# Decoder block on one core: three more pairs of projections in seven-product form, shorter head turns, two score buffers, reordered second half of the out-projection

## The diff under test

`PLAIN` holds only head 3, so 15 pairs instead of 12 go through the seven products, and a turn of heads 0 to 2 has 8 units instead of 12. The order of two units and the weight slots of the `gc` and `cb` tiles change. The places of turned probabilities, values and merges in the lists are later in short turns. Scores have two buffers, and the exponent is written into the score buffer, one column to the left. In the out-projection's second half VectorE's list and the places of mean, variance and spread change. GpSimd makes the third weight difference of the first pair one step earlier.

```diff
-PLAIN = (0, 1, 2, 3)
+PLAIN = (3,)
...
-    UNITS += [(_i, 0), (_i + 1, 0), (_i, 1), (_i + 1, 1)]
+    UNITS += [(_i, 0), (_i + 1, 0)] + ([(_i + 1, 1), (_i, 1)] if _k in PLAIN else [(_i, 1), (_i + 1, 1)])
...
+SAME_SLOTS = HEAD_TILES.index((PLAIN[0], "gc", 1))
+def head_slot(t):
+    return (t + 1) % 2 if t < SAME_SLOTS else t % 2
+def before_in_slot(t):
+    return t - 2 if t < SAME_SLOTS or t >= SAME_SLOTS + 2 else 2 * SAME_SLOTS - 1 - t
...
-[(block_at(b, 14, 11), "turn", b) ...] + [(block_at(b, 20, 15), "values", b) ...]            # PE
+[(block_at(b, 14, 12.5), "turn", b) ...] + [(block_at(b, 20, 20.4), "values", b) ...]
-    [(block_at(b, 15.2, 12.1), "turn", b) ...], [(block_at(b, 21.2, 16.1), "values", b) ...]  # ACT
+    [(block_at(b, 15.2, 13.6), "turn", b) ...], [(block_at(b, 21.2, 21.5), "values", b) ...]
-    [(LAST_TURN + 14 + 4 * m, "mix_first", m) for m in range(6)],
+    [(LAST_TURN + 24.3 + 3 * m, "mix_first", m) for m in range(6)],
-    [(block_at(b, 16.2, 13), "turn", b) ...], [(block_at(b, 22.2, 17.2), "values", b) ...]    # DVE
+    [(block_at(b, 16.2, 16.3), "turn", b) ...], [(block_at(b, 22.2, 25.5), "values", b) ...]
-    [(out_end(DT - 1) + 0.4 + 0.1 * m, "x_second", m) for m in range(1, DT)])
+    [(out_end(DT - 1) + 0.4 + 0.1 * m, "x_second", m) for m in range(1, 3)])
-    [(block_at(NB * k + 3, 25, 20), "merge_first", k) ...], [(block_at(NB * k + 7, 25.5, 20.5), "merge_second", k) ...]
+    [(block_at(NB * k + 3, 25, 28), "merge_first", k) ...], [(block_at(NB * k + 7, 25.5, 28.5), "merge_second", k) ...]
...
-            exps = sb(st, "exps", [P, G * 2 * P + 1])
+            sc_even = sb(st, "sc_even", [P, G, 2 * P + 2])
-            sc = sb(st, "sc", [P, G, 2 * P + 1])
+            sc = sb(st, "sc", [P, G, 2 * P + 2])
+        def sc_of(b):
+            return sc if b % 2 else sc_even
...
                 low(FIRST_HIGH)
                 low(SECOND_SUM)
+                if c == 0:
+                    third()
                 low(SECOND_LOW)
-                pool.tensor_tensor(wide(block_raw(A21)), wide(block_raw(A11)), wide(block_raw(A21)),
-                                   ALU.subtract).then_inc(c_sum_s, 1)
+                if c:
+                    third()
...
-                    act.activation(prob_and_sink(g, lo), sc[:, g, lo:], ACT.Exp, ...)
+                    act.activation(sc_of(b)[:, g, lo:2 * P + 1], scores_and_sink(b, lo)[:, g], ACT.Exp, ...)
...
             out_high_part(13)
             root(0)
             ffn_high_part(0, out_s, DT)
+            norm_high(0, range(3))
             out_high_part(14)
             out_high_part(15)
-            norm_high(0, range(4))
+            norm_high(0, range(3, 6))
             ffn_high_part(1, out_s, DT)
-            norm_high(0, range(4, DT))
+            norm_high(0, range(6, DT))
...
-            for v in range(DT, OUT_TILES):
-                if v != OUT_TILES - 2:
-                    out_sum(v)
-                if v == DT + 1:
-                    dve.wait_ge(res_s, DT)
-                    centre(0)
-                if v == DT + 3:
-                    invert(0)
-                if v == DT + 4:
-                    normalise_half(0, range(4))
-                if v == DT + 5:
-                    normalise_half(0, range(4, DT), 6, lambda: out_sum(OUT_TILES - 2))
+            out_sum(DT)
+            dve.wait_ge(res_s, DT)
+            centre(0)
+            x_sum(1, 3)
+            out_sum(DT + 1)
+            x_sum(1, 4)
+            x_sum(1, 5)
+            out_sum(DT + 2)
+            invert(0)
+            x_sum(1, 6)
+            out_sum(DT + 3)
+            normalise_half(0, range(2))
+            x_sum(1, 7)
+            normalise_half(0, range(2, 3))
+            out_sum(DT + 4)
+            normalise_half(0, range(3, 6))
+            out_sum(DT + 5)
+            normalise_half(0, range(6, DT))
+            out_sum(DT + 6)
+            out_sum(DT + 7)
...
-                project_out(1, v, {DT + 1: {2: lambda: mean(0)}, DT + 3: {7: lambda: variance(0)},
-                                   DT + 4: {4: lambda: spread(0)}}.get(v, {}))
+                project_out(1, v, {DT: {7: lambda: mean(0)}, DT + 3: {0: lambda: variance(0), 5: lambda: spread(0)}}.get(v, {}))
```

More of the change, by code:

```diff
@@ L97 @@
 PRE = 4
+PREP = 9
 STEP = [12 if _k in PLAIN else 8 for _k in range(NKV)]
 TURN_AT = [sum(8 * n for n in STEP[:_k]) for _k in range(NKV)]
+SAME_SLOTS = HEAD_TILES.index((PLAIN[0], "gc", 1))
[3 more added lines that the diff above has]
+    return t - 2 if t < SAME_SLOTS or t >= SAME_SLOTS + 2 else 2 * SAME_SLOTS - 1 - t
 def kind_count(u):
@@ L133 @@
 BLOCKS = range(NKV * NB)
-PE_STEPS = sorted([(block_at(b, 0), "scores", b) for b in BLOCKS] + [(block_at(b, 14, 11), "turn", b) for b in BLOCKS]
-                  + [(block_at(b, 20, 15), "values", b) for b in BLOCKS])
+PE_STEPS = sorted([(block_at(b, 0), "scores", b) for b in BLOCKS] + [(block_at(b, 14, 12.5), "turn", b) for b in BLOCKS]
+                  + [(block_at(b, 20, 20.4), "values", b) for b in BLOCKS])
 ACT_STEPS = scheduled(
@@ L140 @@
     [(-40, "weight", 0), (-33, "weight", 1)],
-    [(unit_end(last_unit(t - 2)) + 0.2, "weight", t) for t in range(2, len(HEAD_TILES))],
+    [(unit_end(last_unit(before_in_slot(t))) + 0.2, "weight", t) for t in range(2, len(HEAD_TILES))],
     [(unit_end(last_unit(len(HEAD_TILES) - 2 + v)) + 0.2, "out_weight", v) for v in range(2)],
@@ L144 @@
     [(block_at(b, 4.3), "exp", b) for b in BLOCKS],
-    [(block_at(b, 15.2, 12.1), "turn", b) for b in BLOCKS],
-    [(block_at(b, 21.2, 16.1), "values", b) for b in BLOCKS],
+    [(block_at(b, 15.2, 13.6), "turn", b) for b in BLOCKS],
+    [(block_at(b, 21.2, 21.5), "values", b) for b in BLOCKS],
     [(-30 if k == 0 else block_at(NB * k - 6, 8.1), "keys", k) for k in range(NKV)],
     [(-31 if k == 0 else block_at(NB * k - 7, 8.1), "value_rows", k) for k in range(NKV)],
-    [(LAST_TURN + 14 + 4 * m, "mix_first", m) for m in range(6)],
+    [(LAST_TURN + 24.3 + 3 * m, "mix_first", m) for m in range(6)],
     [(LAST_TURN + 63.8, "mix_first", m) for m in (6, 7)],
@@ L159 @@
     [(block_at(b, 8.2, 7.5), "exp", b) for b in BLOCKS],
-    [(block_at(b, 16.2, 13), "turn", b) for b in BLOCKS],
-    [(block_at(b, 22.2, 17.2), "values", b) for b in BLOCKS],
+    [(block_at(b, 16.2, 16.3), "turn", b) for b in BLOCKS],
+    [(block_at(b, 22.2, 25.5), "values", b) for b in BLOCKS],
     [(-29 if k == 0 else block_at(NB * k - 6, 4.6, 4.1), "value_rows", k) for k in range(NKV)],
@@ L167 @@
     [(-27 if k == 0 else block_at(NB * k - 1, 8.5, 7.7), "sink", k) for k in range(NKV)],
-    [(LAST_TURN + 14.8 + 4 * m, "mix_first", m) for m in range(6)],
+    [(LAST_TURN + 25.3 + 3 * m, "mix_first", m) for m in range(6)],
     [(LAST_TURN + 64.6, "mix_first", m) for m in (6, 7)],
@@ L174 @@
     [(LAST_TURN + 107 + 0.1 * m, "mix_second", m) for m in range(2, 6)],
-    [(LAST_TURN + 113.2 + 0.1 * (m - 6), "mix_second", m) for m in (6, 7)],
+    [(LAST_TURN + 112 + 0.1 * (m - 6), "mix_second", m) for m in (6, 7)],
     [(out_end(DT - 2) + 0.4, "x_second", 0)],
-    [(out_end(DT - 1) + 0.4 + 0.1 * m, "x_second", m) for m in range(1, DT)])
+    [(out_end(DT - 1) + 0.4 + 0.1 * m, "x_second", m) for m in range(1, 3)])
 POOL_STEPS = scheduled(
     [(-39, "weight", 0), (-32, "weight", 1)],
-    [(unit_end(last_unit(t - 2)) + 1.5, "weight", t) for t in range(2, len(HEAD_TILES))],
+    [(unit_end(last_unit(before_in_slot(t))) + 1.5, "weight", t) for t in range(2, len(HEAD_TILES))],
     [(unit_end(last_unit(len(HEAD_TILES) - 2 + v)) + 1.5, "out_weight", v) for v in range(2)],
-    [(block_at(NB * k + 3, 25, 20), "merge_first", k) for k in range(NKV)],
-    [(block_at(NB * k + 7, 25.5, 20.5), "merge_second", k) for k in range(NKV)],
+    [(block_at(NB * k + 3, 25, 28), "merge_first", k) for k in range(NKV)],
+    [(block_at(NB * k + 7, 25.5, 28.5), "merge_second", k) for k in range(NKV)],
     [(out_end(v - 2) + 1.5, "out_weight", v) for v in range(2, DT)],
@@ L345, in bias_of, with scores_and_sink, prob_of @@
             return bias if k % 2 else bias_even
-        prob = exps[:, 0:G * 2 * P].rearrange("p (g k) -> p g k", g=G)
-        def prob_and_sink(g, lo):
-            return exps[:, g * 2 * P + lo:(g + 1) * 2 * P + 1]
+        def sc_of(b):
+            return sc if b % 2 else sc_even
+        def scores_and_sink(b, lo):
+            return sc_of(b)[:, :, lo + 1:]
+        def prob_of(b):
+            return sc_of(b)[:, :, 0:2 * P]
         scores_ps = ps[:, SCORE:SCORE + 2, :].rearrange("p b (g k) -> p (b g) k", k=2 * P)
@@ L676, in _, with low_part @@
                                pattern=[[1, 2 * P]], channel_multiplier=-1).then_inc(tables, 1)
-            def low_part(count, slot):
+            def low_part(count, slot, raw_slot=None):
                 pool.wait_ge(w_hi_s, count)
-                pool.tensor_tensor(w_lo[:, slot], raw[:, slot], fp(w_hi[:, slot]), ALU.subtract).then_inc(w_lo_s, 1)
```

(59 more changed lines are left out.)

## What the kernel has to compute

```python
proj = x @ w_in                       # (1024 x 1024) @ (1024 x 6656)
q, k, v, cb, cc, ch, g_conv, g_attn = split(proj)   # 16 query heads, 4 key/value heads of 64
y_conv = cb * causal_conv3(cc * ch, conv_w)          # per channel
# per block of 128 queries and the 256 keys before and in it, window 128:
s = q k^T / 8 + alibi, masked;  m = max(max(s), sink)
p = exp(s - m) / (sum(exp(s - m)) + exp(sink - m));  y_attn = p v
merged = sigmoid(g_conv) * y_conv + sigmoid(g_attn) * y_attn
x = layer_norm(ALPHA * x + merged @ w_out)
hid = silu(x @ w_gate) * (x @ w_up)                  # width 2816
out = layer_norm(ALPHA * x + hid @ w_down)
```

## The kernel as it stood

| | before |
|---|---|
| median of 3 runs | 1359.15 us (1354.24 to 1359.17) |
| profiled execution, time / span | 1358.13 / 1356.3 us |
| TensorE busy | 1340.0 us (99%), 6506 matmuls |
| VectorE busy | 848.1 us (63%) |
| GpSimd busy | 724.8 us (53%) |
| ScalarE busy | 528.0 us (39%) |
| mean granted TensorE clock | 0.996 |

### One profiled run, no edit

How to read it: one execution, slowest core, us unless ns; L and a number is a source line. 1 busy time by engine, 2 the same in 40 slices (tenths; PEclk the granted TensorE clock), 3 DMA queues, 4 the chain that set the end, 5 groups by cost and what they waited for, 6 DMA issues and landing times. The chain is left out here.

```text
span 1356.3 us, 18062 instructions
## 1 busy us (share of the span) xinstructions
PE 1340.0 (99%) x6506; PEld 1176.5 (87%) x6506; DVE 848.1 (63%) x1167; ACT 528.0 (39%) x973; POOL 724.8 (53%) x487
## 2 busy tenths in 40 slices
PE   9999999999999999999899999999999999999997
PEld 8888888888888888888788888888888888888886
DVE  5665555576867778787968754545546455464547
ACT  6422322336565565755345332232322313223143
POOL 5588788721222121336682775563756637566374
PEclk9999999999999999999999999999999999999999
DMA  6111222121111111112330221211212112111113
GB/s 187 48 55 55 62 63 63 51 59 48 32 34 45 47 32 32 47 48 78 109 93 1 70 71 47 71 54 39 70 46 70 53 40 70 46 59 58 47 55 125
DMA packets 128816, 80.58 MB, mean 59 GB/s; under 512 B 8816, under 2 KB 123504, under 8 KB 128752
## 3 DMA queue, kind: packets, MB, share of 16 engines
q1 hardware_dynamic: 128752, 79.73, 19.8%
HBM read 75.53 MB, written 4.19 MB: 59 GB/s over the span
## 5 line engine op out<-in xcount | busy, mean ns | idle before, releaser
L828 POOL TENSOR_TENSOR w_lo<-raw,w_hi 128x512 fp32r<-128x512 f32 x80 | 110.3, 1379 | 204.0 <-ACT w_hi L1201 204.0
L679 POOL TENSOR_TENSOR w_lo<-raw,w_hi 128x1024 fp32r<-128x1024 f32 x28 | 68.5, 2447 | 219.9 <-ACT w_hi L887 209.9
L1664 DVE TENSOR_TENSOR res<-res,ps 128x512 f32<-128x512 f32 x128 | 87.2, 687 | 59.8 <-PE ps L1835 59.8
L1833 PE MATMUL ps<-hid_hi,wd_hi 128*128 128x512 f32 x320 | 121.5, 380 | 0.1
L1834 PE MATMUL ps<-hid_lo,wd_hi 128*128 128x512 f32 x320 | 121.3, 379 | 0.0
L1835 PE MATMUL ps<-hid_hi,wd_lo 128*128 128x512 f32 x320 | 121.3, 379 | 0.0
L2127 PE MATMUL ps<-act_hi,w_hi 128*128 128x512 f32 x320 | 121.3, 379 | 0.0
L2128 PE MATMUL ps<-act_lo,w_hi 128*128 128x512 f32 x320 | 121.3, 379 | 0.0
L2129 PE MATMUL ps<-act_hi,w_lo 128*128 128x512 f32 x320 | 121.3, 379 | 0.0
L1833 PE MATMUL ps<-act_hi,w_hi 128*128 128x512 f32 x272 | 104.5, 384 | 0.0
L1834 PE MATMUL ps<-act_lo,w_hi 128*128 128x512 f32 x272 | 103.1, 379 | 0.0
(11 more groups left out here) (262 smaller groups left out, 3590.1 us busy)
## 6 DMA issues: line engine op xcount, KB each, us to landing
raw<-in_w_in SPq DMA_DIRECT2D x28, 512.0 KB, 3.8
raw<-in_w_in SPq DMA_DIRECT2D x48, 256.0 KB, 3.0
raw<-in_w_gate SPq DMA_DIRECT2D x40, 256.0 KB, 2.8
raw<-in_w_up SPq DMA_DIRECT2D x40, 256.0 KB, 3.2
raw_d<-in_w_down SPq DMA_DIRECT2D x20, 512.0 KB, 3.4
raw<-in_w_out SPq DMA_DIRECT2D x16, 512.0 KB, 4.0
xs<-in_x SPq DMA_DIRECT2D x8, 512.0 KB, 6.9
out<-rows SPq DMA_DIRECT2D x7, 512.0 KB, 2.7
```

Of the source, the lines that this page charges most:

```text
L828: pool.tensor_tensor(wide(ring(w_lo, n)), src, fp(wide(ring(w_hi, n))), ALU.subtract).then_inc(pl_s, 1)
L1664: dve.tensor_tensor(tile, tile, bank, ALU.add).then_inc(add_s, 1)
L1833: pe.matmul(bank, w_h(t), hi, start=(t == 0), stop=False)
```

## Expected

The prediction took TensorE to bound the kernel. From 1359 us it took 8 for fewer matmuls and 5 for the out-projection, and added 5 for VectorE's cycle: 1351 us, between 1341 and 1363 us.

## Timing with the edit

The kernel now needs 4.6% more time.

The changed kernel takes 1418.94 us (median of 4, 1418.25 to 1419.33) beside 1358.65 us before: ratio 1.0462, 95% interval 1.0449 to 1.0474. It is 60.3 us slower.

A forecast was written before the change was run, and what follows sets the result against it.

The forecast's parts named there:

- 36 fewer matmuls, 7.7 us: Three pairs go from the plain form, 96 matmuls, to seven products, 84: 36 fewer x 0.2146 us, 7.7 us saved.
- A VectorE cycle of 8.0 us a block against 7.7 us of TensorE, 5 to 7 us given back: Shortened head turns: VectorE slightly slower than TensorE per block, 24 blocks x 0.3 = 7 us lost, likelier 5 than 10.
- The longer leads let some blocks catch up: Shortened head turns: longer leads let some blocks recover, so the loss is likelier 5 us than 10.
- Out-projection: 5 us gained: Out-projection: moved sums bring mean and variance 4 to 9 us earlier, against TensorE's wait and slow clock; 5 us gained.
- First weight difference, at most 1 us: First weight difference: its new order was to be worth at most 1 us.
- The strongest way to the other side, 1372 us: Head turns: VectorE sets the pace at 8.8 us per block, 26 us lost, about 1372 us; chance of slower 0.16.

## Review

### Why the prediction was wrong

The forecast was 1351 us, between 1341 and 1363 us; the changed kernel took 1418.94 us. The main cause of the 60.3 us is the order of VectorE's list in the shortened head turns. A period is the round of one attention block and one unit of 24 matmuls. In the list the gating of a block (its first step is `o_sum`) stood behind the queries' low part and the softmax of the same period. Both need TensorE's work of that period, and TensorE's values need the gating before the period is over, so that every round passes through both engines in turn, a ring of waits. TensorE waited 50.7 us in 22 places for it, and its granted clock was 0.95 from 351 to 640 us. In all 71.3 us were lost in the turns, against the 10.6 us by which the saving in the turns (61.8 us) exceeds the growth of the seven-product stage (51.2 us). Shown by moving steps with the work unchanged: the queries' low part behind the gating alone took 34.8 us off (1384.1 us), the gating ahead of the low part and the softmax alone 25.6 us (1393.3 us), both 43.0 us (1375.9 us); leaving out some 23 us of VectorE work, with the order as it was, took 1.6 us off, which is within noise. The second score buffer and the exponent written in place stayed in all of these, so they are not the main cause; what they cost by themselves was not measured.

Point by point:

- *36 fewer matmuls, 7.7 us.* Right: 6470 in place of 6506, and the seven-product stage grew by 51.2 us where the turns lost 288 matmuls, 61.8 us. The 2.9 us beyond the 7.7 us are a wait of 1.8 us that is gone and about 1 us of the prologue.
- *A VectorE cycle of 8.0 us a block against 7.7 us of TensorE, 5 to 7 us given back.* This step failed, by more than ten times. 71.3 us were lost. The work was counted rightly enough (58 us a turn forecast, 174 us for three; VectorE was busy 180 of the 250 us from 354 to 604 us), but the cycle was summed as if VectorE never waited for TensorE. It waited 36.7 us for the queries' high part and 16.0 us for scores, and its rounds took 11.5 to 13.4 us where a round held a unit of queries, not 8.0 us. The place of a step in one list was compared with the work, and not with what stands ahead of it in the list and what that waits for.
- *The longer leads let some blocks catch up (the later places of the steps in the lists).* Wrong: VectorE's gating stood 2.9 eighths of a unit (1.9 us) ahead of the values that need it, but behind a softmax whose scores come only 4.4 eighths (2.8 us) before those values, while low part, softmax and `o_sum` take 1.41 + 2.4 + 0.85 = 4.7 us, and 3.3 us in a round without a low part. That sum could have been made from the trace of the kernel before, and gives a wait in every round. Putting the old places back did not help either (1425.5 us): there TensorE waited 52.2 us for the turned low part.
- *Out-projection: 5 us gained.* Wrong, nothing: 68.1 us before and after. The 2.9 us wait for the squares is gone, and its slow clock too (1.00 in place of a mean of 0.95 over the 65 us), but TensorE now waits 3.5 us for the reciprocal of the deviation, 1.4 us for the channel sum of the mean, and 1.7 us ahead of a matmul at 714.5 us for which the profile names no releaser (0.5 us before). The idle time of this stretch grew by 3.1 us, about what the clock gave back (by estimate 0.05 x 65 = 3.3 us). VectorE in the changed kernel before the reciprocal:

```profile
732.13 2.83 DVE L1533 TENSOR_TENSOR res<-act_hi,act_lo 128x512 f32<-128x512 f32 x1
734.89 0.68 DVE L1582 SCALAR_TENSOR_TENSOR res<-res,ps 128x512 f32<-128x512 f32 x1
735.49 5.01 DVE L1533 TENSOR_TENSOR res<-act_hi,act_lo 128x512 f32<-128x512 f32 x2
740.42 0.67 DVE L1582 SCALAR_TENSOR_TENSOR res<-res,ps 128x512 f32<-128x512 f32 x1
741.01 0.16 DVE L1555 RECIPROCAL inv<-std 128x4 f32<-128x4 f32 x1
```

  The deviation was ready at 734.8 us. The sums that were moved behind the centring now stand ahead of the reciprocal, and took 2.5 to 2.8 us each, against 0.68 us for the shortest, while GpSimd worked beside them. That this order costs the gain is read from the trace; no run took it apart.
- *First weight difference, at most 1 us.* A wait of 1.8 us for VectorE at 87.6 us, early in the seven-product stage, is gone. Which edit did it was not isolated.
- *The strongest way to the other side, 1372 us.* Right in direction, and wrong in cause and size: it had VectorE's work setting the pace at 8.8 us a block. That pace is near what the kernel shows once both moves are made (9.0 us a period with a low part, 1375.9 us), and there VectorE idles only 0.35 us in such a period. But its work is not the only limit there: with most of the scaling left out as well, some 23 us of work, only 5.7 us went (1370.2 us) and VectorE waited 18.1 us for ScalarE's turned high part, so a loop of VectorE and ScalarE lies close behind.

What stays open is how the last 20 us (1375.9 against 1355.8 us) divide. With both moves made 26.8 us are still lost in the turns, and 19.9 us of them are waits for the gating. Of these, 12.6 us lie in the six periods in which VectorE makes the keys' low part; three of them take 10.8 us, and in them VectorE and GpSimd collide (last section). No run took these collisions away.

### What to carry to other kernels

Before a period is shortened in a kernel of fixed lists, follow every wait once round the engines: for each step that another engine needs in this period, add up all that stands ahead of it in its list from the first step that waits for that other engine, and compare it with the distance between the two on the other engine. Shares of busy time and the sum of work say nothing on this; when both engines show idle time after the change, look for a ring of waits and move a step out of it before taking work away. Moving one step may only let another take its place, so check all of them. Then look at the next loop, since the first hides it and a relief may only turn into a wait for a third engine.

### What the runs showed of the hardware

Two kernels had the same total of waits for the gating, and the one with fewer, longer pieces was slower. With only the queries' low part moved behind the gating TensorE waited 28.2 us in 22 places, 2.3 us at most, and the granted clock was 1.00 in all the turns. With only the gating moved ahead it waited 28.2 us in 15 places, up to 3.4 us, some 25 us slices of the turns show 0.86 to 0.93, and the kernel took 9.2 us longer (1393.3 against 1384.1 us). That the clock makes the 9.2 us fits its means, 0.988 against 0.996, but no run isolated it. The kernel with the gating moved, after a wait of 2.69 us:

```profile
472.08 0.77 PE L2027 MATMUL ps<-pt_hi,vs 128*128 128x512 f32 x1 [2.69 <-DVE o_sum L1525]
472.64 0.63 PE L2027 MATMUL ps<-pt_lo,vs 128*128 128x512 f32 x1
473.06 0.63 PE L2027 MATMUL ps<-pt_hi,vs 128*128 128x512 f32 x1
473.49 0.63 PE L2027 MATMUL ps<-pt_lo,vs 128*128 128x512 f32 x1
```

From the second on they start 0.42 us apart in place of 0.215 us, the lower of the two levels of the clock (1.2 GHz in place of 2.4). The Trainium skill, page "TensorE: Matmul & The Clock Gate", section "What's actually happening", says that the gate knows only these two; the trace agrees, with 0.42 and 0.215 us between starts, so the 0.86 to 0.93 of a slice are means over both.

VectorE was held up where it and GpSimd both read two tiles. With the gating ahead of the softmax and the queries' low part behind it, the keys' low part took 2.66 us and a gating 2.25 us, where the same steps took 1.22 and 0.42 us in the next period. VectorE, then GpSimd:

```profile
377.55 2.66 DVE L1442 TENSOR_TENSOR ks_lo<-kst,ks_hi 64x1024 fp32r<-64x1024 f32 x1
...
383.69 2.25 DVE L1528 SCALAR_TENSOR_TENSOR tga<-tga,o_sum 128x256 f32<-128x256 f32 x1
```

```profile
376.76 2.37 POOL L696 TENSOR_TENSOR w_lo<-raw,w_hi 128x1024 fp32r<-128x1024 f32 x1 [20.25 <-ACT w_hi L912]
383.31 2.35 POOL L696 TENSOR_TENSOR w_lo<-raw,w_hi 128x1024 fp32r<-128x1024 f32 x1 [4.18 <-ACT w_hi L912]
```

The extra 1.44 and 1.83 us are about what GpSimd's instruction still had to run: 1.58 and 1.97 us. The Trainium skill, page "SBUF — State Buffer", section "SBUF: two separate sides", says that an instruction of VectorE with two SBUF inputs and one of GpSimd that reads SBUF take the pair of ports they share by turns, each for its whole length. These four rows agree.
